# A routing list summed on chip, an output buffer cleared in attention, and rounded token projections with an earlier turn, in a one-core encoder layer

## The chip, the cores and the metric

The kernel runs on one core of a Trainium2 chip. The core has four engines that compute: TensorE (PE in the profile; its weight loads are the row PEld), VectorE (DVE), ScalarE (ACT) and GpSimd (POOL). SyncE (SP) issues DMAs. The metric is the device time of one execution in microseconds, as the median of several.

## The reference

One layer of an encoder over 2,048 tokens of width 1,024, in float32. Cut to what matters here:

```python
h = rms_norm(x, norm_mix_w); proj = h @ w_in          # split by columns:
# z_a (512), gates (16), q_b (8 heads x 64), k_b, v_b (2 heads x 64 each), and delta-net q, k, v
o_a = gdn_group(...)                                   # bidirectional gated delta net
o_b = bidir_gqa_blocks(q_b, k_b, v_b)                  # softmax attention over all tokens
x = x + concat(o_a, o_b) @ w_out
# mixture of experts: best of 4 groups, then the 2 best of its 8 experts
order = argsort(e_flat, stable=True)                   # assignments sorted by expert
dest = pad_start[e_sorted] + (arange(n_assign) - count_start[e_sorted])   # slot of each assignment
x_buf = zeros((n_blocks * 128, D)).at[dest].set(xf[tok_sorted])
y_buf = each block of 128 slots through its expert: (silu(xb @ w_gate[e]) * (xb @ w_up[e])) @ w_down[e]
out = zeros((T, D)).at[tok_sorted].add(y_buf[dest] * gate_sorted)
out = rms_norm(x + out, final_norm_w)
```

There are 64 blocks of 128 slots (an expert's last block may be partly empty, and blocks after the last used one are empty).

## The kernel before

The work is cut into stages, run one after the other with a barrier of all engines between them (class `Stage`). Inside a stage each engine has its own program, and engines wait for one another by semaphores. The order on each engine is the order in which its program is written. Matrix products are mostly done in a rounded format: each float32 operand is split into a rounded part (`..._first`, made by ScalarE) and the rest (`..._rest`, made by VectorE by subtraction), and three products, first by first, first by rest and rest by first, stand for the one.

**Token projections** (`project_tokens`) go over 16 tiles of 128 tokens. For each tile ScalarE takes the sum of squares (L265), VectorE normalizes into `xn` (L313), TensorE turns `xn` by eight transposes into `tp` (L368), VectorE multiplies by the norm weights into `xT` (L317), ScalarE rounds it (L277), and VectorE subtracts (L320). TensorE multiplies it with the weights of z and of q in three products for each of eight slices k (L379, 24 products each), then turns the next tile, and then makes kv and the gates (272 columns) in eight plain float32 products from the unrounded `xT` (L386). `tp` and `pk` exist once, `xT` twice. Weights of z and of q come in one DMA each (L226, L228), are rounded in one operation each (L272) and subtracted in one each (L325). Ahead of the second tile's normalization, VectorE waits for the rope tables and the rows of the q and k norms (L357), all loaded on SyncE's queue behind the weights. GpSimd only issues the stores of `xT`, z, qk and v (L247 to L252).

**Attention** (`attention`) has a short preparing block, in which GpSimd fills `fill_d` with ones and `minus_max` with zeros (L1302, L1303), VectorE then copies from `fill_d`, and VectorE and ScalarE spread the loaded keys into `k_in` (L1317, L1329). The main block runs over 16 tiles. SyncE loads queries and stores outputs for each tile (`tile` in the sync program).

**Routing** (`route`) is one chain of small operations on VectorE. It makes, for all 16 tiles at once, the slot of each assignment, `dest` (L1998, 128 x 32), and then the table of blocks and experts that later engines read (L2000 to L2030). Lines `link(...)` wait for each operation before the next one. Two products on TensorE count the assignments (L2045, L2046). GpSimd writes the list of tokens by slot, `slot_token` in HBM, with 32 indirect DMAs of 128 numbers each, once for each tile and choice (L2057). SyncE clears that list first (L1922) and loads weights of experts 0 and 1 behind (L2079).

**Experts** (`experts`) runs over the used blocks. GpSimd fetches a block's 128 token numbers from `slot_token` (L2218), waits, and gathers the rows (L2221), two blocks ahead. TensorE turns the rows (L2367), ScalarE and VectorE split them and the weights in pieces (L2237, L2316), and TensorE makes gate, up and down (L2379). SyncE first clears the rows of y that belong to unused blocks, in a loop over all 64 blocks with a DMA in 17 of them (L2190 to L2192), and then loads each further expert's weights when the slot is free (L2194 on). After it, `combine` gathers two rows of y for each token.

## Time and profile before

| | us |
|---|---|
| median of 3 runs (3414.48 to 3419.74) | 3414.82 |
| the profiled execution's own time | 3413.58 |
| its span from first to last instruction | 3412.0 |

| engine | busy us | share of the span |
|---|---|---|
| TensorE | 2974.9 | 87% |
| VectorE | 2369.2 | 69% |
| ScalarE | 1915.8 | 56% |
| GpSimd | 539.2 | 16% |

The token stage lasts from 0 to about 302 us, attention from 1329.7, the routing stage from 2385.7 to 2465.2, the experts to about 3336, and the combination to the end. Busy time is a mean over stages with different limits; what matters is which wait ends last in a stage. A row of the timeline gives the start and the length of an instruction, and in brackets how long its engine stood before it and what released it.

### The profile page before, as it was taken

How to read it: one execution, taken by the hardware profiler on the slowest of the kernel's cores; microseconds unless marked ns; L12 is line 12 of the kernel's file. 1: busy time of each engine (PE TensorE's matmuls, PEld its weight loads, DVE VectorE, ACT ScalarE, POOL GpSimd, SP SyncE). 2: the span in 40 equal slices, each digit the busy share in tenths (PEclk: the TensorE clock that was granted, in tenths of full speed). 3: DMA queues.
4: the chain of work that ended last, by engine and by line, in shares of the span. 5: the costliest groups of instructions: out<-in, count | busy, mean ns of one | idle time of the engine just before them, and what ended most of it. 6: DMA issues, size and time to landing. Idle time of an engine off the chain costs nothing. (4 is left out here: it accounts for less than half of the span.)

```text
span 3412.0 us, 51271 instructions
## 1 busy us (share of the span) xinstructions
PE 2974.9 (87%) x16920; PEld 2416.2 (71%) x16920; DVE 2369.2 (69%) x2857; ACT 1915.8 (56%) x2444; POOL 539.2 (16%) x582
## 2 busy tenths in 40 slices
PE   7996999578888886999999998999099999999990
PEld 5774887468887785677777775787078888888870
DVE  4554655455555554888888886554379998999977
ACT  4443454234344443788878877222078887888862
POOL 0110000065555550000000000000411101111103
PEclk9998999789999997999999999999599999999995
DMA  4324122221221113000000001544377799977947
GB/s 147 110 104 145 50 71 93 63 80 62 65 88 62 61 62 106 16 13 19 15 18 18 18 6 49 190 175 147 106 272 252 269 352 397 364 249 290 363 179 308
DMA packets 278484, 465.38 MB, mean 136 GB/s; under 512 B 57205, under 2 KB 131957, under 8 KB 277386
## 3 DMA queue, kind: packets, MB, share of 16 engines
q1 hardware_dynamic: 252186, 378.91, 32.1%
q0 software_dynamic: 19456, 60.87, 5.0%
q10 hardware_dynamic: 6768, 24.64, 1.8%
q8 instruction: 43, 0.70, 0.1%
q14 instruction: 31, 0.25, 0.0%
HBM read 357.40 MB, written 107.00 MB: 136 GB/s over the span
## 5 line engine op out<-in xcount | busy, mean ns | idle before, releaser
L1539 DVE TENSOR_TENSOR probs_rest<-probs,probs_first 128x1024 fp32r<-128x1024 f32 x256 | 313.4, 1224 | 83.8 <-ACT probs_first L1595 82.8
L1589 ACT ACTIVATE probs<-scores_by_key 128x1024 f32<-128x1024 f32 x256 | 262.9, 1027 | 139.8 <-PE scores_by_key L1440 139.7
L1525 DVE TENSOR_REDUCE row_max<-scores_by_query 128x1 f32<-128x1024 f32 x251 | 306.2, 1220 | 24.4 <-PE scores_by_query L1452 23.3
L1595 ACT ACTIVATE probs_first<-probs 128x1024 fp32r<-128x1024 f32 x256 | 271.5, 1060 | 8.2
L2316 DVE TENSOR_TENSOR w_piece_rest<-w_up_slots,w_piece_first 128x2048 fp32r<-128x2048 f32 x94 | 215.5, 2293 | 53.6 <-ACT w_piece_first L2237 53.6
L2237 ACT ACTIVATE w_piece_first<-w_gate_slots 128x2048 fp32r x94 | 180.9, 1924 | 125.3 <-issue 73.0
L2316 DVE TENSOR_TENSOR w_piece_rest<-w_down_slots,w_piece_first 128x2048 fp32r<-128x2048 f32 x94 | 215.1, 2289 | 19.9 <-ACT w_piece_first L2237 18.3
L2316 DVE TENSOR_TENSOR w_piece_rest<-w_gate_slots,w_piece_first 128x2048 fp32r<-128x2048 f32 x94 | 215.5, 2292 | 18.1 <-ACT w_piece_first L2237 15.5
L1462 PE MATMUL pv<-probs_first,v_first 128*65 128x512 f32 x512 | 205.6, 402 | 0.7 <-DVE probs_rest L1539 0.7
L2057 POOL DMA_INDIRECT scratch_slot_token<-token_ids,dest x32 | 32.3, 1010 | 1095.5 <-DVE dest L1998 1082.6
L1464 PE MATMUL pv<-probs_rest,v_first 128*65 128x512 f32 x512 | 202.2, 395 | 0.0
L1463 PE MATMUL pv<-probs_first,v_rest 128*64 128x512 f32 x512 | 201.4, 393 | 0.0
L2237 ACT ACTIVATE w_piece_first<-w_down_slots 128x2048 fp32r x92 | 176.8, 1922 | 34.8 <-PE up_psum L2379 34.3
L1054 DVE TENSOR_TENSOR T_f<-T_f,bank_fb 128x256 f32<-128x256 f32 x80 | 33.7, 421 | 211.5 <-PE bank_fb L1169 155.8
L2237 ACT ACTIVATE w_piece_first<-w_up_slots 128x2048 fp32r x94 | 180.0, 1915 | 0.0
L490 PE MATMUL proj_b<-x_first,w_first 128*128 128x512 f32 x384 | 155.3, 404 | 15.7 <-DVE x_rest L615 15.7
L1452 PE MATMUL scores_by_query<-k_first,q_parts 128*128 128x512 f32 x502 | 161.0, 402 | 5.5 <-DVE row_max L1525 4.2
L1435 PE MATMUL scores_by_key<-q_parts,k_first 128*128 128x512 f32 x512 | 163.0, 399 | 0.0
L1440 PE MATMUL scores_by_key<-q_shift,k_rest 65*128 65x512 f32 x512 | 162.2, 398 | 0.2 <-ACT q_shift L1604 0.2
L2379 PE MATMUL gate_psum<-w_piece_first,rows_T_first 128*128 128x512 f32 x376 | 152.7, 406 | 2.7 <-DVE rows_T_rest L2320 2.7
L2379 PE MATMUL down<-w_piece_first,hidden_T_first 128*128 128x512 f32 x376 | 151.9, 404 | 2.7 <-ACT y_block L2258 2.7
L490 PE MATMUL proj_b<-x_first,w_rest 128*128 128x512 f32 x384 | 151.2, 394 | 0.0
(464 smaller groups left out, 8100.8 us busy)
## 6 DMA issues: line engine op xcount, KB each, us to landing
w_gate_slots<-in_w_gate SPq DMA_DIRECT2D x32, 2048.0 KB, 12.9
w_up_slots<-in_w_up SPq DMA_DIRECT2D x32, 2048.0 KB, 15.8
w_down_slots<-in_w_down SPq DMA_DIRECT2D x32, 2048.0 KB, 9.7
scratch_y<-y_block ACTq DMA_DIRECT2D x47, 512.0 KB, 6.4
scratch_y<-zeros_g SPq DMA_DIRECT2D x17, 512.0 KB, 4.9
x_in<-in_x SPq DMA_DIRECT2D x16, 512.0 KB, 4.0
scratch_xT<-xT_tile POOLq DMA_DIRECT2D x16, 512.0 KB, 4.5
scratch_feat<-features SPq DMA_DIRECT2D x8, 1024.0 KB, 4.2
```

Of the source, the lines that this page charges most:

```text
L490: ins = pe.matmul(out, w[:, b % 2, k, :], x[:, k, c * 512:(c + 1) * 512], start=k == 0 and x is x_first and w is w_first, stop=k == KD - 1 ...
L1435: pe.matmul(st[:, s % S_RING, x, :], k_first[:, un.g, keys], flat(q_parts[:, un.j, group(un.g), :]), start=True, stop=False)
L1462: pe.matmul(out, v_first[:, kt, un.g, :], first, start=kt == 0, stop=False)
L1463: pe.matmul(out[0:ATT_D, :], v_rest[:, kt, un.g, :], first, start=False, stop=False)
L1464: ins = pe.matmul(out, v_first[:, kt, un.g, :], rest, start=False, stop=kt == TILES - 1)
L1525: dve.tensor_reduce(peak[:, un.g, x // 2, x % 2:x % 2 + 1], flat(sweep_place(x % room)[:, :, :]), AX.X, ALU.max).then_inc(peaked.sem, 1)
L1539: dve.tensor_tensor(at_slot(p_rest), at_slot(prob), at_slot(p_first).bitcast(F32), ALU.subtract).then_inc(rest_ready.sem, 1)
L1589: act.activation(pair_of(prob[:, s % P_RING, :, :]), pair_of(st[:, s % S_RING, :, :]), ACT.Exp, scale=SCALE).then_inc(exped.sem, 1)
L1595: act.activation(pair_of(p_first[:, s % P_RING, :, :]), pair_of(prob[:, s % P_RING, :, :]), ACT.Copy).then_inc(first_ready.sem, 1)
L2237: act.activation(w_first[:, place(b, j, x), :], src, ACT.Copy).then_inc(w_rounded, 1)
L2316: dve.tensor_tensor(w_rest[:, at_place, :], src, w_first[:, at_place, :].bitcast(F32), ALU.subtract).then_inc(ready.sem, 1)
L2379: ins = pe.matmul(out, x, w[:, at_place, cols:cols + 512], start=start and n == 0, stop=stop and n == 2)
```

## The change

It has three parts.

1. Token projections. The weights of z and q come and are split in four quarters each (two slices k a quarter), with a semaphore for each quarter; ScalarE rounds three quarters of z before the first tile's `xT`, and VectorE subtracts the first two between the steps of the first tile. kv is made in the rounded form too, 24 products instead of 8; GpSimd makes its two weight parts (one copy, one subtraction over 128 x 2,176 elements) before its stores. The transposes of the next tile move ahead of q's last slice (three products).
2. Clearing. A DMA of 1 MB for each of attention's 16 tiles clears blocks 32 to 63 of y from a zero tile that GpSimd fills at the stage's start. The clearing in the expert stage and what belonged to it go.
3. The routing list. Each assignment's slot is taken apart into block and row; VectorE marks them (token number at the block, one at the row) and TensorE sums 32 products of 128 x 128 by 128 x 64 into a table of tokens by row and block, which stays on chip as `slot_tokens`. The 32 scatters go, and so does the fetch of each block's list: GpSimd copies a column of the table.

The diff, cut to its core:

```diff
+        kv_first, kv_rest = sb("w_kv_first", [P, KD, NK], F32R), sb("w_kv_rest", [P, KD, NK], F32R)
+        CHUNKS = 4
+        KC = KD // CHUNKS
+        some = lambda c: slice(c * KC, (c + 1) * KC)
...
-                sp.dma_start(w_zq[:, :, Z0:Q0], w[:, :, C_Z:C_GATES]).then_inc(z_weights_in, 16)
+                for c in range(CHUNKS):
+                    sp.dma_start(w_zq[:, some(c), Z0:Q0], w[:, some(c), C_Z:C_GATES]).then_inc(zq_in[0][c], 16)
                 load(0, 1)
-                sp.dma_start(w_zq[:, :, Q0:K0], w[:, :, C_ATT:C_ATT + GDN_W]).then_inc(q_weights_in, 16)
+                for c in range(CHUNKS):
+                    sp.dma_start(w_zq[:, some(c), Q0:K0], w[:, some(c), C_ATT:C_ATT + GDN_W]).then_inc(zq_in[1][c], 16)
...
             @block.gpsimd
             def _(pool):
+                pool.wait_ge(weights_in, 32)
+                pool.tensor_copy(kv_first[:, :, :], w_kv[:, :, :]).then_inc(kv_rounded, 1)
+                pool.wait_ge(kv_rounded, 1)
+                pool.tensor_tensor(kv_rest[:, :, :], w_kv[:, :, :], kv_first[:, :, :].bitcast(F32), ALU.subtract).then_inc(kv_ready, 1)
...
                 row_stats(0, 0)
-                round_weights(0)
+                for c in range(CHUNKS - 1):
+                    round_weights(0, c)
                 round_xT(0, 0)
-                round_weights(1)
+                round_weights(0, CHUNKS - 1)
+                for c in range(CHUNKS):
+                    round_weights(1, c)
...
-                def normalize(i, j):
+                def normalize(i, j, first=False):
...
                     dve.tensor_scalar(xn[:, j, :], x_in[:, j, :], stat[:, j, 2:3], None, ALU.mult).then_inc(normed[j], 1)
+                    if first:
+                        rest_of_weights(0, 0)
...
                                       ALU.mult).then_inc(xT_ready[j], 1)
+                    if first:
+                        rest_of_weights(0, 1)
...
-                normalize(0, 0)
-                for n in range(2):
-                    rest_of_weights(n)
+                normalize(0, 0, True)
+                for c in range(2, CHUNKS):
+                    rest_of_weights(0, c)
+                for c in range(CHUNKS):
+                    rest_of_weights(1, c)
...
                     for n, out in enumerate((pz, pq)):
-                        pe.wait_ge(w_ready, n + 1)
                         pe.wait_ge(*(taken if n else z_ready).last(i, j))
                         for k in range(KD):
+                            if k % KC == 0:
+                                pe.wait_ge(w_ready, n * CHUNKS + k // KC + 1)
                             for x, w in ((xT_first, w_first), (xT_first, w_rest), (xT_rest, w_first)):
                                 ins = pe.matmul(out[:, :], x[:, j, k, :], w[:, k, n * GDN_W:(n + 1) * GDN_W],
                                                 start=k == 0 and x is xT_first and w is w_first, stop=k == KD - 1 and x is xT_rest)
+                            if n == 1 and k == 6 and not last:
+                                transposes(*following(i, j))
                         ins.then_inc(projected[j], 1)
-                    if not last:
-                        transposes(*following(i, j))
-                    pe.wait_ge(weights_in, 32)
+                    pe.wait_ge(kv_ready, 1)
                     for k in range(KD):
-                        ins = pe.matmul(pk[:, :], xT[:, j, k, :], w_kv[:, k, :], start=k == 0, stop=k == KD - 1)
+                        for x, w in ((xT_first, kv_first), (xT_first, kv_rest), (xT_rest, kv_first)):
+                            ins = pe.matmul(pk[:, :], x[:, j, k, :], w[:, k, :], start=k == 0 and x is xT_first and w is kv_first, stop=k == KD - 1 and x is xT_rest)
...
                 @block.gpsimd
                 def _(pool):
+                    pool.memset(zeros[:, :], 0.0).then_inc(zeros_set, 1)
                     pool.memset(fill[:, :], 1.0).then_inc(filled, 1)
...
+                    sp.dma_start(dr["y"].rearrange("(t a p) w -> t p a w", p=P, a=2)[bass.ds(i * 2 + (j + N_BLOCKS // 4), 1)].rearrange("o p a w -> (o p) a w"),
+                                 zeros[:, :].unsqueeze(1).broadcast_to([P, 2, D_MODEL])).then_inc(zeroed, 16)
+
+                sp.wait_ge(zeros_set, 1)
...
+                sp.wait_ge(zeroed, 16 * (N_BLOCKS // 4))
...
-                sp.dma_start(dr["slot_token"], dr["c_slot0"]).then_inc(cleared, 16)
...
-                dve.tensor_copy(dest[:, :, :], col[:, 0:TOP_K, :]).then_inc(marks["dest"], 1)
+                link(dve.tensor_copy(dest[:, :, :], col[:, 0:TOP_K, :]))
+                flat = lambda x: x.rearrange("p k t -> p (k t)")
+                link(ts(slot_int[:, 0, :], flat(dest[:, :, :]), 7, None, ALU.logical_shift_right))
+                own.mark(ts(slot_int[:, 1, :], flat(dest[:, :, :]), P - 1, None, ALU.bitwise_and))
+                own.wait()
+                link(dve.tensor_copy(slot_part[:, :, :], slot_int[:, :, :]))
+                marked = in_block[:, :, :, :].rearrange("p k t b -> p (k t) b")
+                link(tt(marked, slot_part[:, 0, :].unsqueeze(2).broadcast_to([P, ROWS, N_BLOCKS]),
+                        iota[:, 0:N_BLOCKS].unsqueeze(1).broadcast_to([P, ROWS, N_BLOCKS]), ALU.is_equal))
+                for k in range(TOP_K):
+                    own.mark(tt(in_block[:, k, :, :], in_block[:, k, :, :], along(tokens[:, :], N_BLOCKS), ALU.mult))
+                own.wait()
+                for k in range(TOP_K):
+                    half = slice(k * TILES, (k + 1) * TILES)
+                    tt(in_row[:, half, :], slot_part[:, 1, half].unsqueeze(2).broadcast_to([P, TILES, P]),
+                       iota[:, :].unsqueeze(1).broadcast_to([P, TILES, P]), ALU.is_equal).then_inc(marks["rows"], 1)
...
-                link(ts(eb[:, 3:4], incl[0:1, N - 1:N], -16.0, 16.0 * N_BLOCKS, ALU.mult, ALU.add))
-                link(dve.tensor_copy(table[:, BT_STORES, 0:4], eb[:, 0:4]))
+                link(dve.tensor_copy(table[:, BT_STORES, 0:3], eb[:, 0:3]))
+                dve.wait_ge(placed, 1)
+                link(dve.tensor_copy(slot_tokens[:, :], by_slot[:, :]))
...
-            @block.gpsimd
-            def _(pool):
-                pool.wait_ge(cleared, 16)
-                pool.wait_ge(marks["dest"], 1)
-                n = 0
-                for t in range(TILES):
-                    for k in range(TOP_K):
-                        if n >= 2:
-                            pool.wait_ge(scattered[n % 2], 16 * (n // 2))
-                        pool.indirect_dma_start(dr["slot_token"], bass.IndirectOffsetOnAxis(ap=dest[:, k, t:t + 1], axis=0),
-                                                tokens[:, t:t + 1], None).then_inc(scattered[n % 2], 16)
-                        n += 1
-                for x in range(2):
-                    pool.wait_ge(scattered[x], 16 * (n // 2))
+                for k in range(TOP_K):
+                    pe.wait_ge(marks["rows"], k + 1)
+                    for t in range(TILES):
+                        n = k * TILES + t
+                        ins = pe.matmul(by_slot[:, :], in_row[:, n, :], in_block[:, k, t, :], start=n == 0, stop=n == ROWS - 1)
+                ins.then_inc(placed, 1)
...
-                last = last_block(sp)
-                sp.wait_ge(zeros_set, 1)
-                with sp.Fori(0, N_BLOCKS) as b:
-                    with sp.If(b >= last + 1):
-                        sp.dma_start(tile_rows(dr["y"], b).rearrange("p (a w) -> p a w", w=ZW),
-                                     zeros[:, :].unsqueeze(1).broadcast_to([P, D_MODEL // ZW, ZW])).then_inc(zeroed, 16)
...
-                def gather(b, j, k):
+                def gather(b, j):
                     if not early(b, 2):
                         pool.wait_ge(*turned.now(b - 2))
-                    pool.dma_start(ids[:, j, :], tile_rows(dr["slot_token"], b)).then_inc(ids_in[j], 16)
-                    pool.wait_ge(ids_in[j], k)
+                    pool.tensor_copy(ids[:, j, :], slot_tokens[:, at_block(b)]).then_inc(ids_ready.sem, 1)
+                    pool.wait_ge(*ids_ready.now(b))
                     pool.sem_inc(passed, 1)
                     pool.indirect_dma_start(rows[:, j, :], None, dr["h2"], bass.IndirectOffsetOnAxis(ap=ids[:, j, :], axis=0)).then_inc(gathered[j], 16)
                 for b in range(2):
-                    gather(b, b, 16)
-                block_loop(pool, last_block(pool), lambda b, j: gather(b + 1, 1 - j, of_parity(b + 1, 1 - j)))
+                    gather(b, b)
+                block_loop(pool, last_block(pool), lambda b, j: gather(b + 1, 1 - j))
```

How the instructions move on three engines. In the token stage, on TensorE, after q's products of slice 6 (`proj_q`); before:

```order
L379 MATMUL proj_q<-w_zq_first,xT_first 128x512
L379 MATMUL proj_q<-w_zq_rest,xT_first 128x512
L379 MATMUL proj_q<-w_zq_first,xT_rest 128x512
L368 MATMUL transposed<-ident_a,xn 128x128 x8
L386 MATMUL proj_kv<-w_kv,xT_tile 128x272 x8
```

And now, at the same place:

```order
L389 MATMUL transposed<-ident_a,xn 128x128 x8
L400 MATMUL proj_q<-w_zq_first,xT_first 128x512
L400 MATMUL proj_q<-w_zq_rest,xT_first 128x512
L400 MATMUL proj_q<-w_zq_first,xT_rest 128x512
L408 MATMUL proj_kv<-w_kv_first,xT_first 128x272
L408 MATMUL proj_kv<-w_kv_rest,xT_first 128x272
L408 MATMUL proj_kv<-w_kv_first,xT_rest 128x272
```

The transposes have moved ahead of three q products, and the eight kv products have become 24 (the last three rows, eight times).

In the routing stage, on VectorE, from `dest` (slots) to the table of blocks; before:

```order
L1998 CAST dest<-columns_f 128x32
L2000 TENSOR_TENSOR block_compare<-blocks_upto,iota 1x2048
L2002 TENSOR_REDUCE block_expert<-block_compare 1x64
L2003 TENSOR_SCALAR block_expert<-block_expert 1x64
L2004 CAST block_expert_int<-block_expert 1x64
```

And now:

```order
L2032 CAST dest<-columns_f 128x32
L2035 TENSOR_SCALAR slot_int<-dest 128x32
L2036 TENSOR_SCALAR slot_int<-dest 128x32
L2038 CAST slot_part<-slot_int 128x64
L2040 TENSOR_TENSOR block_marked<-slot_part,iota 128x2048
L2043 TENSOR_TENSOR block_marked<-block_marked,token_ids 128x1024 x2
L2047 TENSOR_TENSOR row_marked<-slot_part,iota 128x2048 x2
L2050 TENSOR_TENSOR block_compare<-blocks_upto,iota 1x2048
```

Eight operations stand between `dest` and the table's first comparison.

On GpSimd, from the end of the routing stage into the experts; before:

```order
L2057 DMA scratch_slot_token<-token_ids,dest 8320x1 x32
L1916 UNCONDITIONAL_BRANCH
L55 ISA
L2212 UNCONDITIONAL_BRANCH
L2218 DMA row_tokens<-scratch_slot_token 128x1
L2221 DMA rows<-scratch_h,row_tokens 128x1024
```

And now, from the end of attention's preparing block on:

```order
L1314 UNCONDITIONAL_BRANCH
L55 ISA x3
L2243 UNCONDITIONAL_BRANCH
L2249 COPY row_tokens<-slot_tokens 128x1
L2252 DMA rows<-scratch_h,row_tokens 128x1024
```

The scatters are gone, and the gather stands behind a copy instead of a DMA.

## Rows read from the trace of the kernel before

**Rows 1.** Stretches: start:end, length, busy us of each engine, PEclk, DMA share, GB/s.

```profile
44.60:287.50 242.90, 239.94 (x1072) 191.58 (x1072) 137.44 (x222) 100.34 (x161) 37.36 (x60) 1.00 0.29 99
1348.00:2100.00 752.00, 743.31 (x3388) 524.70 (x3388) 644.96 (x631) 590.67 (x630) 0.00 (x0) 0.99 0.07 21
...
2520.00:2560.00 40.00, 39.51 (x187) 32.62 (x186) 35.25 (x21) 31.89 (x23) 4.35 (x4) 1.00 1.04 379
...
2415.00:2425.00 10.00, 0.00 (x0) 0.00 (x0) 8.03 (x29) 0.00 (x0) 7.39 (x7) 0.50 0.01 0
```

**Rows 2.** Timeline, second tile of the token stage: start, length, engine, line, operation.

```profile
44.66 0.50 PE L379 MATMUL proj_z<-w_zq_first,xT_first 128*128 128x512 f32 x1 [0.20 <-DVE xT_rest L320]
...
56.01 1.04 PE L368 MATMUL transposed<-ident_a,xn 128*128 128x128 f32 x8
56.88 3.83 PE L386 MATMUL proj_kv<-w_kv,xT_tile 128*128 128x272 f32 x16
57.26 1.23 DVE L317 TENSOR_TENSOR xT_tile<-transposed,norm_mix_cols 128x1024 f32<-128x1024 f32 x1 [4.14 <-PE transposed L368]
...
60.97 0.50 PE L379 MATMUL proj_z<-w_zq_first,xT_first 128*128 128x512 f32 x1 [0.26 <-DVE xT_rest L320]
```

**Rows 3.** Timeline, start of the token stage, three engines' rows one after another.

```profile
12.02 1.22 DVE L317 TENSOR_TENSOR xT_tile<-transposed,norm_mix_cols 128x1024 f32<-128x1024 f32 x1 [2.08 <-PE transposed L368]
...
38.69 0.16 DVE L311 RECIPROCAL stat_a<-stat_a 128x1 f32<-128x1 f32 x1 [11.77 <-DMA rope_sin<-c_sin]
...
9.41 5.52 SPq L230 DMA_DIRECT2D w_kv<-in_w_in  x1
...
22.40 0.77 PE L379 MATMUL proj_z<-w_zq_first,xT_first 128*128 128x512 f32 x1 [10.42 <-issue]
...
27.66 0.50 PE L379 MATMUL proj_z<-w_zq_first,xT_first 128*128 128x512 f32 x1
...
39.70 1.10 PE L368 MATMUL transposed<-ident_a,xn 128*128 128x128 f32 x8 [3.35 <-DVE xn L313]
```

**Rows 4.** One line's own view: the 16-column load of kv's weights (L230), issue to landing.

```profile
DMA to landing us min/median/max: 13.8/13.8/13.8
```

**Rows 5.** GpSimd's groups: line, operation, shapes, count, busy us, mean ns, idle before.

```profile
L922 POOL TENSOR_TENSOR q_grown_f<-q_channels,grow_f 128x512 f32<-128x512 f32 x16 | 20.7, 1292 | 0.0
...
L1302 POOL MEMSET fill_d<- 128x2048 f32 x1 | 1.8, 1805 | 48.0 <-POOLq L56 48.0
```

**Rows 6.** Timeline, start of attention, VectorE.

```profile
1335.68 1.23 DVE L1329 COPY k_in<-k_raw 128x2048 f32<-128x2048 f32 x1 [1.32 <-DMA k_raw<-scratch_qk]
```

**Rows 7.** Timeline, end of the stage before routing, and the routing stage.

```profile
2380.87 3.62 PE L1862 MATMUL router<-w_router,h_T 128*128 128x36 f32 x16 [1.11 <-ACT h_T L1744]
...
2385.73 1.28 ACT L2035 ACT_TABLE_LOAD   x1 [1.00 <-PEq L56]
...
2413.40 2.27 DVE L2000 TENSOR_TENSOR block_compare<-blocks_upto,iota 1x2048 f32<-1x2048 f32 x1
...
2423.77 0.16 DVE L2030 CAST block_table<-block_expert 1x4 int32<-1x4 f32 x1
...
2458.58 0.97 POOL L2057 DMA_INDIRECT scratch_slot_token<-token_ids,dest  x1 [1.16 <-DMA scratch_slot_token<-token_ids,dest]
2465.20 0.34 SPq L2187 DMA_DIRECT2D ident_g<-c_ident  x1
```

**Rows 8.** Timeline, head of the expert stage.

```profile
2465.71 0.58 POOL L2218 DMA_DIRECT2D row_tokens<-scratch_slot_token  x1 [6.16 <-POOLq L56]
...
2468.99 0.98 POOL L2221 DMA_INDIRECT rows<-scratch_h,row_tokens  x1 [2.70 <-DMA row_tokens<-scratch_slot_token]
...
2477.83 0.80 PE L2379 MATMUL gate_psum<-w_piece_first,rows_T_first 128*128 128x512 f32 x1 [2.37 <-DVE rows_T_rest L2320]
...
2498.17 24.77 SPq L2192 DMA_DIRECT2D scratch_y<-zeros_g  x17
```

**Rows 9.** Waits of the expert stage: who waited for whom, us in total, times, longest.

```profile
POOL row_tokens L2218 <- PE rows_turned L2367: 515.8, 46, 16.9
```

55 lines of the change are left out of this document (27 added, 28 removed).

## The prediction

> **What bounds the kernel now.** I first read the table of stretches [rows 1]: for each stretch it gives how long each engine worked. In the token stage TensorE works 239.9 of 242.9 us, in most of attention 743.3 of 752, and in the expert stage 39.5 of 40. In these stages only work on TensorE's own path can be saved, and anything put on another engine is free as long as it is not late. The change touches three places, so I then read, in order of time, one tile of the token stage [rows 2], that stage's start [rows 3], the start of attention [rows 6], and the routing stage with the head of the experts [rows 7, 8]. There, TensorE stands still, and the time is a chain of small steps on other engines: that is where most can be won.
>
> **Part 1a, token projections in steady state.** In a tile TensorE does 48 products of 512 columns from 44.66 to 56.01, so 11.35 us or 0.236 us each, then eight transposes, then kv in 3.83 us (16 instructions of 0.239 us), and the next tile's z starts at 60.97: a period of 16.31 us [rows 2]. A chain runs beside kv: the transposes end (their successor starts at 56.88), VectorE multiplies into xT (1.23 us), ScalarE rounds, VectorE subtracts, and z follows 4.09 us after 56.88, having stood 0.26 us for that subtraction. So kv and the chain are nearly balanced, and the chain is the longer: a shorter kv alone would bring nothing. The change moves the transposes ahead of the last three q products, 3 x 0.236 = 0.7 us, and the whole chain goes with them. Now these 0.7 us and kv stand beside the chain.
>
> The new kv is 24 products of 272 columns in the rounded form. No row shows such a product. Bounds: from below 0.111 us, an instruction of eight transposes (0.87 us from 56.01 to 56.88, 128 columns) [rows 2]; from above 0.236 us, the same kind with 512 columns. The time goes with the columns: 272/512 of 0.236 is 0.125 us, which I take, so kv takes 3.0 us. Then 0.7 + 3.0 = 3.7 us, less than the chain's 4.09 us. The chain sets the period and stays so up to (4.09 - 0.7)/24 = 0.141 us a product. The period becomes 16.31 - 0.7 = 15.6 us. There are 14 such periods, -9.8 us, and the last tile, with no successor, has kv alone: 3.83 - 3.0 = -0.8 us. Sum **-10.6 us**. Other waits keep their cover: xn of the next tile is ready well before its transposes (VectorE waited 4.14 us for the transposes in the row at 57.26), and 0.7 of those 4.14 us is used up.
>
> The Trainium skill ("TensorE: Matmul & The Clock Gate", Back-to-back issue gap) gives an isolated product N/2.4 GHz plus 2.5 ns, 0.116 us for 272 columns and 0.216 us for 512. The trace has 0.236 us for the latter, so the row is used. By the page kv would take 2.8 us, and the chain would still set the period.
>
> **Part 1b, its start.** Weights in quarters let z of tile 0 start sooner: now it starts at 22.40, after the rounding and the subtraction of all of z's weights. xT of tile 0 is made at 12.02 + 1.22 = 13.24; with quarters, one piece of 1,024 elements (about 1.2 us) and xT's rest (1.2 us) follow on VectorE, so z can start near 15.7, 6.7 us earlier. But this is not what the next tile waits for. VectorE stands until 38.69 for the last rope load (11.77 us of waiting) before it may normalize tile 1, and TensorE turns tile 1 at 39.70 [rows 3]. The loads keep their bytes and order, six more DMA instructions come before the rope loads (0.34 us each where nothing backs up, as SyncE's at 2465.20 [rows 7]), and the queue is backed up already (the 16-column load took 5.52 us to issue [rows 3]), so the rope's landing moves by 0 to 2.0 us; I take 0.5. What becomes late next: TensorE now finishes q's first seven steps near 29 us and stands some 10 us before the transposes. Before z at 22.40 it had stood 10.42 us, and its first twelve products came at half pace, 0.44 us each (the 1.2 GHz level), until 27.66. At 39.70, after 3.35 us of standing, the transposes took 1.10 us, full pace [rows 3]. At half pace for 5.3 us from 39.70: transposes 1.9 us, three q products 1.3, nine kv products at 0.25, then fifteen at 0.125, ending at 46.9 instead of z's start at 44.66: +2.2 us. Sum **+2.7 us**, bounds 0 and +6 (rope 2 us late, and the store of tile 0's xT, late on GpSimd, falling among the rope loads, 1 to 2 us).
>
> The same skill page (What's actually happening) says that idle TensorE falls back to 1.2 GHz and needs work to rise again, and so speaks against this move. The row at 22.40 agrees; without it the start would cost 0.5 us.
>
> GpSimd makes kv's two parts first: 2,176 elements copied, then subtracted. It can start when the 16-column load lands, 9.41 + 13.8 = 23.2 us [rows 3, 4]. The subtraction has a near row, 1.29 us for 512 elements, so 5.5 us; the copy lies between the memset's 0.88 ns an element (1.9 us) and the same 2.5 ns (5.5 us) [rows 5]. Ready by 31 to 35 us, 37 with late loads; TensorE needs it at 42.9. Cost 0. Queued behind it on GpSimd are the stores of tile 0's xT and z, whose buffers are needed only at tile 2 and at z of tile 1, near 57 us. Part 1 in all: **-7.9 us**.
>
> **Part 2, clearing y.** Added: 16 DMAs of 1 MB in attention, one a tile, while the DMA engines are busy 0.07 of the time [rows 1]. SyncE issues each after the query loads and the store of its tile, and its next load is wanted a tile later. The cover is attention's product time; cost 0, bound +0.5 us a tile if TensorE did feel it. A memset of 1,024 elements on GpSimd (half of 1.8 us) comes ahead of the fill on which VectorE's casts wait. VectorE then waited 1.32 us for k_raw [rows 6], so 0.9 us fits. Removed: SyncE's loop over 64 blocks and its 17 DMAs until 2522.9 [rows 8], behind which the loads of expert 2 stood. TensorE stands 0.5 us in 2520 to 2560 with these late loads [rows 1], so at most that is won. Sum **0**.
>
> **Part 3a, the routing list.** Removed: 32 scatters, the last issued at 2458.58; the next stage starts at 2465.20 [rows 7]. VectorE had been done with the table at 2423.77 + 0.16 = 2423.93. Added on VectorE between dest and the table, whose first comparison now starts at 2413.40: dest's wait, two shifts and a copy of 32 or 64 elements, some 0.2 us each as the table's last, 0.9 us; one comparison over 2,048 elements, 2.27; two products over 1,024, about 1.2 each; two comparisons over 2,048, 2.25 each; 10.1 us in all. One small table operation goes. So the first half of the marks is ready at 2421.2, the second at 2423.4, and the table at 2433.8.
>
> TensorE then does 32 plain products of 64 columns, two instructions each (as kv's eight are 16). The near row is the router's: 16 instructions of 36 columns in 3.62 us, 0.226 us each, at the 1.2 GHz level [rows 7]. 64 x 0.226 = 14.5 us gives 2435.7. From below: half pace for 5.3 us as at the start, then about 0.12 us each, gives 2431.7. VectorE's final copy (0.2 us) waits for the later of the two, so it ends between 2434.0 and 2435.9; I take 2435. Entering the routing stage ScalarE stood 1.00 us from its last work to its first [rows 7], so the experts start at 2436.0 instead of 2465.2: **-29.2 us**. The weights of experts 0 and 1, which they need, had landed: DMA share is 0.01 from 2415 on [rows 1]. **What is late next** is TensorE's sum or VectorE's table, nearly at the same time.
>
> **Part 3b, the experts' head.** GpSimd issued the fetch of the token list at 2465.71 and could issue the gather at 2468.99, having waited 2.70 us; TensorE's first gate product at 2477.83 hangs on it through transposes and rounding [rows 8]. The copy on chip takes about 0.1 us and its wait 0.1 to 0.3, so the gather is issued about 3.0 us sooner. VectorE and ScalarE have only the first gate piece to do there and are free. **-3.0 us**. Later gathers are two blocks ahead: GpSimd waited 515.8 us in all for TensorE [rows 9], so nothing more is won.
>
> **Sum.** -10.6 + 2.7 + 0 - 29.2 - 3.0 = -40.1 us. The span of 3412.0 becomes 3371.9, and the profiled execution (3413.58, 1.58 more) 3373.5. The median is 1.24 above that execution, so the forecast is about **3375 us**.
>
> **Rivals.**
> *kv becomes TensorE's own bound.* If the 272-column product took the 0.236 us of 512 columns, kv would be 5.7 us and the period 0.7 + 5.7 - 4.09 = 2.3 us above the forecast: 14 x 2.3 + 2.7 = 35 us lost, **3410 us**; in between, nothing up to 0.141 us a product and in proportion from there. For it: each product has its own weight load. Against: transposes with such a load came every 0.11 us. Chance 0.07.
> *Slower than before.* If the rounded product at 272 columns ran like the plain one, two instructions of 0.239 us, kv would be 11.5 us: 14 x (0.7 + 11.5 - 4.09) + 8.5 = 122 us lost, about **3497 us**. It decides from about 0.25 us a product on, where the 40 us are eaten. Against: 512-column products of the same form take 0.236 us. Chance 0.02.
> *Attention feels the clearing*, 16 x 0.5 = 8 us: **3383 us**. For it: TensorE is full there. Against: DMA share 0.07. Chance 0.05.
> *The rope loads land sooner* in the new queue, and the earlier z counts: up to 6.7 + 2.7 us, **3366 us**. For it: the queue is full of small pieces and its order shifts. Against: nothing ahead of them is removed. Chance 0.05.
> *The routing stage does not shrink*, since the stage's start hangs on something else: the only other candidate is the weights, long landed; **3404 us**, chance 0.01.
>
> **How the numbers follow.** The forecast has 0.80. Its own bounds: start 0 to +6 around +2.7, routing -28.3 to -30.2, expert head and late loads -2.5 to -4, kv -9 to -11.5; together about 3370 to 3381. The range 3366 to 3386 adds the third and fourth rival and leaves out about 0.1. A measurement of this kernel tells 0.2%, 7 us, from no change. Only the 3497 case is slower by more; within 7 us lies a 3410 case with further losses: faster 0.96, same 0.02, slower 0.02.
>
> **What the profile after will show.** Period of tiles in the token stage 15.6 us and kv products near 0.125 us apart; a wait of TensorE of about 0.4 us for xT's rest each tile. z of tile 0 near 15.7 us, tile 1's transposes still near 39.7 and slow. No zero writes in the expert stage, and loads of expert 2 soon after 2450. From dest to the next stage's first DMA 22.5 us instead of 51.7; first gather 0.5 us after that DMA. The prediction is wrong if the sum of marks takes far over 14 us, if kv products are over 0.141 us apart, or if the tile after the first starts over 4 us late.

## The result and the profile after

| | before | after |
|---|---|---|
| median us | 3414.65 (4 runs, 3410.68 to 3419.74) | 3363.73 (4 runs, 3360.74 to 3367.56) |
| ratio | | 0.9851, 95% interval 0.9834 to 0.9868 |
| span of the profiled execution | 3412.0 | 3362.5 |

The change brings 50.9 us; 40 were forecast. The time lies 2.3 us below the forecast's range. The table gives where it went, by the first instruction of each stage on SyncE:

| stage, us | before | after | difference | forecast |
|---|---|---|---|---|
| token projections | 302.1 | 292.6 | -9.5 | -7.9 |
| features (code unchanged) | 352.8 | 345.9 | **-6.9** | 0 |
| delta-net (unchanged) | 675.2 | 676.1 | +0.9 | 0 |
| attention | 791.2 | 791.3 | 0 | 0 |
| output mix (unchanged) | 264.4 | 263.3 | -1.1 | 0 |
| routing | 79.5 | 50.4 | -29.1 | -29.2 |
| experts and combination | 946.8 | 942.9 | -3.9 | -3.0 |

The routing stage came out as worked out. The surprise is the features stage, in which no line was changed.

**A tile of the token stage.** Timeline of the changed kernel, the second tile, which answers to [rows 2]:

```profile
56.25 1.04 PE L389 MATMUL transposed<-ident_a,xn 128*128 128x128 f32 x8
...
57.51 1.23 DVE L334 TENSOR_TENSOR xT_tile<-transposed,norm_mix_cols 128x1024 f32<-128x1024 f32 x1 [2.96 <-PE transposed L389]
...
57.83 0.29 PE L408 MATMUL proj_kv<-w_kv_first,xT_first 128*128 128x272 f32 x1
...
58.85 1.06 ACT L289 ACTIVATE xT_first<-xT_tile 128x1024 fp32r<-128x1024 f32 x1 [6.65 <-DVE xT_tile L334]
...
60.71 0.29 PE L408 MATMUL proj_kv<-w_kv_first,xT_rest 128*128 128x272 f32 x1
...
61.23 0.50 PE L400 MATMUL proj_z<-w_zq_first,xT_first 128*128 128x512 f32 x1 [0.23 <-DVE xT_rest L339]
```

The 24 kv products start 0.125 us apart ((60.71 - 57.83)/23). z comes after a wait for xT's rest, 4.18 us behind the end of the transposes (their successor starts at 57.05). The transposes of the following tile start at 71.86, 15.61 us behind these.

**Its start**, which answers to [rows 3], two engines' and GpSimd's rows in order of time:

```profile
15.46 0.80 PE L400 MATMUL proj_z<-w_zq_first,xT_first 128*128 128x512 f32 x1 [3.66 <-DVE xT_rest L339]
...
24.32 4.86 POOL L254 TENSOR_TENSOR w_kv_rest<-w_kv,w_kv_first 128x2176 fp32r<-128x2176 f32 x1
...
38.32 0.16 DVE L326 RECIPROCAL stat_a<-stat_a 128x1 f32<-128x1 f32 x1 [16.10 <-DMA rope_sin<-c_sin]
39.33 1.97 PE L389 MATMUL transposed<-ident_a,xn 128*128 128x128 f32 x8 [11.37 <-DVE xn L328]
...
41.95 0.63 PE L400 MATMUL proj_q<-w_zq_first,xT_rest 128*128 128x512 f32 x1
42.37 0.43 PE L408 MATMUL proj_kv<-w_kv_first,xT_first 128*128 128x272 f32 x1
...
43.35 0.29 PE L408 MATMUL proj_kv<-w_kv_first,xT_rest 128*128 128x272 f32 x1
...
45.73 0.39 PE L400 MATMUL proj_z<-w_zq_first,xT_first 128*128 128x512 f32 x1
```

z of tile 0 starts 6.9 us sooner, and TensorE then stands 11.37 us: VectorE waits for the rope load, as forecast. The transposes, q's last products and the first kv products run at half pace (the 1.2 GHz level), and z of tile 1 starts at 45.73 instead of 44.66. kv's weight parts are ready at 29.2 (24.32 + 4.86), long before TensorE wants them.

**Routing**, which answers to [rows 7]; the last row but one is GpSimd's copy of the list, in place of [rows 8]'s fetch:

```profile
2397.33 2.29 DVE L2040 TENSOR_TENSOR block_marked<-slot_part,iota 128x2048 f32<-128x2048 f32 x1
...
2402.05 4.50 DVE L2047 TENSOR_TENSOR row_marked<-slot_part,iota 128x2048 f32<-128x2048 f32 x2
2404.40 13.92 PE L2102 MATMUL slot_tokens_sum<-block_marked,row_marked 128*128 128x64 f32 x64 [17.59 <-DVE row_marked L2047]
...
2415.97 0.16 DVE L2079 CAST block_table<-block_expert 1x3 int32<-1x3 f32 x1
2418.43 0.23 DVE L2081 CAST slot_tokens<-slot_tokens_sum 128x64 int32<-128x64 f32 x1 [2.30 <-PE slot_tokens_sum L2102]
2419.60 0.34 SPq L2227 DMA_DIRECT2D ident_g<-c_ident  x1
2419.63 0.18 POOL L2249 COPY row_tokens<-slot_tokens 128x1 int32<-128x1 int32 x1 [1102.47 <-POOLq L56]
2420.73 1.05 POOL L2252 DMA_INDIRECT rows<-scratch_h,row_tokens  x1 [0.92 <-POOL row_tokens L2249]
```

TensorE's sum takes 13.92 us (14.5 forecast) and ends 2.3 us after VectorE's table. The gather follows the stage's first DMA by 1.1 us, instead of 3.8 us before: 2.7 us sooner, where 3.0 were forecast.

**Features.** ScalarE rounds each of 12 blocks of weights when it has landed. The waits of the block's tile, w_blk, in the kernel before:

```profile
  DMA w_blk<-in_w_in: 65.1, 6
...
DMA to landing us min/median/max: 3.7/7.2/8.3
```

and after:

```profile
  DMA w_blk<-in_w_in: 59.1, 6
...
DMA to landing us min/median/max: 3.6/6.6/8.1
```

### The profile page after: what moved, and what is told of

It is laid out like the page before. It is cut to its first block and busy times, and to the rows that moved or that the text cites. A ratio compares the mean times of both kernels' runs of the same rounds, so it can differ in the third digit from the quotient of the medians.

```text
span 3362.5 us, 51330 instructions
## 1 busy us (share of the span) xinstructions
PE 2978.0 (89%) x17112; PEld 2432.0 (72%) x17112; DVE 2380.3 (71%) x2870; ACT 1917.0 (57%) x2450; POOL 574.4 (17%) x553
## 5 line engine op out<-in xcount | busy, mean ns | idle before, releaser
L2249 POOL COPY row_tokens<-slot_tokens 128x1 int32 (+1 forms) x48 | 50.6, 1055 | 1712.0 <-POOLq L56 1102.5
```

## Experiments

Two theories stood at first. **T1**: the features stage differs from run to run and the change has no part in it. **T2**: the token stage's change shortens it.

### The parts one by one

Each kernel is put together from the two: `a_alone` is before with the changed `project_tokens`; `b_alone` has only the clearing moved, `c_alone` only the routing list; `no_a` has both of these and the old `project_tokens`.

```diff
 # a_alone, against before
-                        ins = pe.matmul(pk[:, :], xT[:, j, k, :], w_kv[:, k, :], start=k == 0, stop=k == KD - 1)
+                        for x, w in ((xT_first, kv_first), (xT_first, kv_rest), (xT_rest, kv_first)):
...
 # b_alone, against before, in experts
-                with sp.Fori(0, N_BLOCKS) as b:
...
 # c_alone, against before
-                    pool.dma_start(ids[:, j, :], tile_rows(dr["slot_token"], b)).then_inc(ids_in[j], 16)
+                    pool.tensor_copy(ids[:, j, :], slot_tokens[:, at_block(b)]).then_inc(ids_ready.sem, 1)
```

> Part 1 alone (token projections): before with the changed token stage, everything else as before. The forecast gave it -7.9 us. In the trace of the changed kernel the token stage is 9.5 us shorter and the features stage after it, whose code is the same, 6.9 us shorter too. Theory T1 (the features stage differs from one profile to the next, by when its weight blocks land, and the change has no part in it): 3414.7 - 9.5 = about 3405 us, and the features stage is 336 or 329 us long without regard to the token stage. Theory T2 (the changed token stage shortens the features stage): 3414.7 - 16.4 = about 3398 us, and features takes near 346 us instead of 353 in this kernel, while it keeps 353 in the three beside it.

> Part 2 alone: y's last 32 blocks are cleared in attention (16 transfers of 1 MB), and the loop over blocks at the experts' head is gone. Forecast: 0, from nothing felt in attention and at most 0.5 us won in the experts: 3414 to 3415 us. Rival (attention feels each transfer by 0.5 us): 3423 us, with attention 8 us longer. If the clearing at the experts' head had held the expert weights back, the experts stage would be shorter by a microsecond or more: 3413 us.

> Part 3 alone: the routing list by products on chip, taken by the gathers from on-chip memory; the clearing stays at the experts' head and the token stage is as before. Forecast: -29.2 in routing and -3.0 at the experts' head, 3414.7 - 32.2 = 3382.5 us. If the features stage gets shorter by layout alone (no token-list array in device memory any more), T2 in another form: 3375 us, with features near 346 us.

> The changed kernel with the token stage of before (Parts 2 and 3 without Part 1). T1: 3363.7 + 9.5 = 3373 us by this profile's stages if its features stage is still short, 3380 us if it is long. T2 (Part 1 brings 16.4 us with the features stage): 3380 us, with features near 353 us in this kernel and in the other two that keep the old token stage.

| kernel | median us (before beside it: 3413.23) | ratio, 95% | token stage | features | routing | experts and combination |
|---|---|---|---|---|---|---|
| before | | | 302.1 | 352.8 | 79.5 | 946.8 |
| a_alone | 3392.09 | 0.9928, 0.9915 to 0.9942 | 292.2 | 345.3 | 77.3 | 945.7 |
| b_alone | 3410.11 | 0.9985, 0.9975 to 0.9994 | 303.5 | 355.4 | 78.3 | 942.2 |
| c_alone | 3380.49 | 0.9894, 0.9879 to 0.9909 | 303.3 | 357.8 | 50.6 | 943.8 |
| no_a | 3382.76 | 0.9909, 0.9894 to 0.9924 | 301.7 | 357.2 | 50.7 | 940.5 |
| after | 3363.73 | 0.9851, 0.9834 to 0.9868 | 292.6 | 345.9 | 50.4 | 942.9 |

T1 falls. The features stage takes 353 to 358 us in the four kernels with the old token stage and 345.3 and 345.9 us in the two with the new one. The three parts alone add up to 56.9 us and the whole change brings 50.9; the intervals, 3 to 6 us either way for each, cover that. Part 1 alone is worth 21 us, more than twice its own stage's 9.9. Part 3 alone brings 32.7 us, as forecast (32.2). Part 2 alone brings 3.1 us, where 0 was forecast. In its profile the experts are 4.6 us shorter, and 3.4 of these stand in their first three blocks. Stretches there of the kernel before (20 to 70 us after the stage's start; columns as in [rows 1]):

```profile
2485.20:2505.20 20.00, 16.46 (x69) 12.62 (x68) 15.72 (x9) 14.46 (x11) 2.05 (x2) 0.91 0.38 123
2505.20:2520.20 15.00, 14.81 (x72) 12.11 (x71) 12.59 (x7) 11.56 (x9) 1.53 (x2) 1.00 1.00 333
2520.20:2535.20 15.00, 15.00 (x72) 12.49 (x71) 12.41 (x8) 12.55 (x9) 0.56 (x1) 1.00 1.04 343
```

and the same stretches of b_alone:

```profile
2489.50:2509.50 20.00, 16.44 (x79) 12.82 (x77) 16.90 (x10) 15.92 (x12) 2.07 (x2) 1.00 0.39 132
2509.50:2524.50 15.00, 15.00 (x70) 12.32 (x69) 13.78 (x9) 12.10 (x10) 1.53 (x2) 1.00 0.69 225
2524.50:2539.50 15.00, 15.00 (x74) 12.52 (x73) 13.84 (x8) 11.88 (x9) 1.55 (x2) 1.00 0.73 262
```

Without the 17 clearing writes the DMA share is 0.7 instead of 1.0, and TensorE has 223 products in these 50 us instead of 213, ten of them in the stretch where the granted clock is 1.00 instead of 0.91. The transposes of `hidden` (`hidden_turned`), once a block, show what each is worth. In the kernel before they start 33.56, 53.27, 71.67 and 89.42 us after the stage's start, in b_alone at 32.83, 50.58, 68.30 and 85.99. So the second and third blocks take 19.71 and 18.40 us with the writes, and 17.75 and 17.72, like all later ones, in b_alone. no_a and the changed kernel, without the writes but with 0.91 in that stretch, take 19.4 and 17.7; c_alone, with both, takes 20.7 and 18.4. Of the 3.4 us some 1 goes with the writes, 1.6 with the clock, and 0.7 falls in the first block; why the clock did not fall in b_alone's profile stays open.

### What shortens the features stage

The profile shows it block by block. Up to 177 to 179 us after the stage's start the kernel before is not behind the changed one; then the stores of features by token begin (1 MB each), and a weight load follows each, five times. Timeline of the kernel before, the first such block:

```profile
479.26 1.83 SPq L449 DMA_DIRECT2D w_blk<-in_w_in  x1
...
487.53 1.06 ACT L533 ACTIVATE w_first<-w_blk 128x1024 fp32r<-128x1024 f32 x1 [8.92 <-DMA w_blk<-in_w_in]
...
491.96 1.83 PE L501 MATMUL to_tokens<-ident_b,silu_out 128*128 128x128 f32 x8 [2.27 <-ACT silu_out L549]
```

The load lands 8.27 us after its issue; ScalarE's rounding stands ahead of its silu, and TensorE waits 2.27 us for that. The transfers in 478.6 to 488.6 us, in 40 slices (GB/s), and the queues:

```profile
GB/s 0 0 0 0 35 289 293 293 291 291 287 291 289 291 231 272 233 209 217 199 236 320 346 342 340 410 270 45 0 0 8 8 10 12 0 0 0 0 0 0
...
q8 instruction: 1, 0.02, 0.7%
```

The bulk is through after 28 slices. Then 0.5 us of nothing and 1 us at 8 to 12 GB/s: a few last packets of the load. One packet of an instruction queue of 0.02 MB lies in this stretch, at 484.8 to 485.3 us, inside the load. Its 0.7% of 16 engines' 10 us is 1.1 us of one engine, near to the 1.4 us by which the load is late (below); that it was the same engine that had the late packets is not shown. There is one such packet in nearly every block of weights, and a block is some 258 of TensorE's instructions long (129 matmuls and 129 weight loads in the row below). In the changed kernel it falls 2 to 5 us ahead of the store. **Theory F**: TensorE's instructions are fetched in pieces of fixed size. One more or fewer instruction ahead of this stage shifts where each fetch falls in a block, and a fetch inside the load makes a last part of it late. The rounded kv adds 16 instructions (24 matmuls and 24 weight loads in place of 16 and 16) to each of the four copies of a tile in the program (two in the loop, two behind it): 64.

This can be tried without the change:

```diff
 # pad_before, against before (pad_after, against after: 192)
+                for _ in range(64):
+                    pe.sem_inc(pad, 1)
                 transposes(0, 0)
                 rounds(pe, None, tile)
```

> The kernel before, with 64 semaphore increments (on a semaphore nobody waits for) at the start of TensorE's program in the token stage, where TensorE stands for its first input anyway. They compute nothing; they move all of TensorE's later instructions 64 places further on, as Part 1 does (its rounded kv products are 64 instructions more). Theory F (the fetch of TensorE's instructions): in the features stage the four long waits for a weight block are long because one packet of the instruction queue falls among that block's load; 64 places move it out of the load. Expected: weight block landings of 6.8 us instead of 8.3, features stage near 346 us instead of 353 to 358, token stage 302 to 303, time 3413 - 9 = 3404 us (3402 to 3408). Rival (the changed token stage shortens features in another way, by its queue or its memory layout): features stays at 353 to 358 us, 3413 us.

> The changed kernel with 192 such increments at the same place: with the 64 instructions of Part 1 this makes 256, one whole block of the instruction fetch, so that the fetches fall as in the kernel before. Theory F: the features stage goes back to 353 to 358 us (from 345.9), the long waits for a weight block to 8.9 us each (from 7.45), the time to 3363.7 + 7 to 11 = 3371 to 3375 us. Rival: features stays near 346 us and the time at 3364 us.

| kernel | median us | before beside it | token stage | features |
|---|---|---|---|---|
| pad_before | 3407.62 (ratio 0.9976, 0.9967 to 0.9985) | 3416.34 | 301.1 | **345.8** |
| pad_after | 3383.74 (ratio 0.9908, 0.9893 to 0.9922) | 3416.34 | 305.3 | **353.7** |

64 instructions that do nothing make the kernel before 8.7 us faster, and a whole block of 256 brings the longer stage back. The time of pad_after is higher than expected for another reason: the increments take time on TensorE. Its first transposes start at 35.05 us instead of 9.85, and the token stage is 12.7 us longer. Of 20 us lost, 7.8 are the features stage. In pad_before the first transposes start at 15.33 instead of 10.04 us, but tile 1 waits for the rope load anyway. A barrier stands between this and the features stage.

All fourteen profiles agree. In the five with the long stage (352.8 to 357.8 us: before, b_alone, c_alone, no_a, pad_after) the fetch lies 4 to 6.5 us behind the issue of the load, and TensorE stands 1.97 to 2.47 us in 24 of the 25 blocks. In the nine with the short stage (345.0 to 347.5 us) it lies 2 to 6 us ahead of the load, and TensorE stands 0.76 to 1.09 us in all 45. The one exception is pad_after's first block: a fetch 6.0 us behind the issue of a load that lands after 6.85, and 0.84 us of standing. b_alone, c_alone and no_a have their first fetch at the same place within 0.5 us, and stand 2.27 to 2.47 us. So not every fetch inside a load makes it late, and what decides that was not found.

The same block in pad_before, timeline:

```profile
479.80 1.83 SPq L452 DMA_DIRECT2D w_blk<-in_w_in  x1
...
486.66 1.06 ACT L536 ACTIVATE w_first<-w_blk 128x1024 fp32r<-128x1024 f32 x1 [7.50 <-DMA w_blk<-in_w_in]
...
491.09 1.06 PE L504 MATMUL to_tokens<-ident_b,silu_out 128*128 128x128 f32 x8 [0.86 <-ACT silu_out L552]
```

and its transfers from 479.37 to 489.37 us, in which no instruction packet lies:

```profile
GB/s 0 0 0 18 276 293 291 291 293 289 285 291 293 240 256 246 213 215 207 211 277 324 338 352 354 332 107 2 0 0 0 0 0 0 0 0 0 0 0 0
```

The load lands in 6.86 us, without the late packets: 1.4 us sooner. But this block gets shorter by 2.5 us. The rest is TensorE's clock. 5 us from the transposes on, first in the kernel before, after 2.27 us of standing:

```profile
491.90:496.90 5.00, 4.94 (x19) 4.33 (x20) 4.46 (x4) 4.98 (x21) 0.00 (x0) 0.66 0.51 210
```

then in pad_before, after 0.86 us:

```profile
491.00:496.00 5.00, 4.91 (x26) 4.23 (x27) 4.43 (x4) 4.98 (x21) 0.00 (x0) 1.00 0.51 210
```

The same time is full in both, with 19 matmuls at a granted clock of 0.66 and 26 at 1.00. The whole block, from one load's issue to the next, before:

```profile
479.26:508.71 29.45, 27.18 (x129) 22.64 (x129) 15.82 (x17) 14.40 (x46) 0.00 (x0) 0.94 0.28 90
```

and in pad_before (the next issue is at 506.77):

```profile
479.80:506.73 26.93, 25.76 (x130) 21.16 (x129) 15.73 (x17) 14.40 (x46) 0.00 (x0) 1.00 0.31 98
```

Not every block pays for the clock. In the kernel before, TensorE stands 2.27, 1.99, 2.22, 2.04 and 2.32 us in the five blocks, and only the first and the third have the lower clock behind it. The second block's 5 us from the transposes on, and the whole of it:

```profile
521.10:526.10 5.00, 4.93 (x26) 4.26 (x27) 4.45 (x4) 4.98 (x21) 0.00 (x0) 1.00 0.51 210
508.71:536.84 28.13, 25.83 (x130) 21.24 (x129) 15.73 (x17) 14.40 (x46) 0.00 (x0) 1.00 0.30 94
```

Against pad_before the four blocks between loads are longer by 2.5, 1.2, 2.4 and 1.0 us, and the stretch from the fifth load to the stage's end by 1.5: 8.5 us. The stretch ahead of the first is 1.5 us shorter, which leaves the stage's 7.0. In pad_after the lower clock follows 2.04 us of standing and does not follow 2.19 and 2.20. So the length of the standing alone does not settle it; what does stays open.

### The start and the period of the token stage

`rope_late` moves one wait of VectorE behind its first normalization; `turn5` and `turn7` move the transposes; `best` has the first two together.

```diff
 # rope_late, against after
-                dve.wait_ge(rope_in, 16 * (2 + NH))
                 rounds(dve, own, tile)
...
                         normalize(*following(i, j))
+                    dve.wait_ge(rope_in, 16 * (2 + NH))
                     dve.wait_ge(*taken.now(i, j))
 # turn5 and turn7, against after
-                            if n == 1 and k == 6 and not last:
+                            if n == 1 and k == 5 and not last:   # turn7: k == 7
```

> The changed kernel, but VectorE waits for the rope tables only after it has normalized the next tile, right ahead of its own use of them. The forecast's reason for the start of the token stage was that the rope load gates tile 1's transposes, so that an earlier z of tile 0 brings nothing. If that is so, tile 1's transposes (39.3 us) come near 28 us, in the last quarter of q's products, and z of tile 1 near 33 to 35 us instead of 45; the rope work of tile 0 on VectorE then delays tile 2 somewhat, and the token stage is 6 to 11 us shorter: 3353 to 3358 us. Rival (tile 1 waits for something else that lands as late, its weights of kv or TensorE's half pace): less than 2 us shorter, 3362 to 3364 us.

> The changed kernel with the next tile's transposes one slice of q (three products, 0.7 us) earlier. By the forecast's working the chain from the transposes over VectorE, ScalarE and VectorE to z (4.09 us) sets the period of 15.61 us, with TensorE standing about 0.4 us a tile. Then this move takes the chain out, kv's products become the bound, and the period is 15.2 us: 14 x 0.4 = 5.5 us shorter, about 3358 us. Rival (TensorE's own products are the bound already, or xn isn't ready that early): 0, about 3364 us.

> The changed kernel with the next tile's transposes back behind all of q's products, ahead of kv, as before the change; kv's products stay in the rounded form. The forecast says that the chain from the transposes to z (4.09 us) sets the period and that a shorter kv alone brings nothing: period 16.31 us again instead of 15.61, token stage 14 x 0.7 = 9.8 us longer than in the changed kernel, 302.4 us, time 3373.5 us. Rival (kv's products were what bounded the period): 15.6 us stays, 3364 us.

> The changed kernel with both moves of the token stage that each gained alone: the wait for the rope tables behind the normalization of the next tile (3350.4 us alone) and the next tile's transposes one slice of q earlier (5.4 us of the token stage alone). They act at different places, the start and the steady state, so they should add up: token stage 284.5 - 5.4 = 279 us, time 3345 us. Rival: with a period of 15.2 us the rope work of tile 0, late on VectorE, holds the second or third tile back and eats part of it: 3347 to 3350 us.

| kernel | median us | token stage | against the changed kernel's 292.6 | expected stage |
|---|---|---|---|---|
| rope_late | 3350.43 | 284.5 | -8.1 | -6 to -11 |
| turn5 | 3357.96 | 287.2 | -5.4 | -5.5 |
| turn7 | 3370.32 | 301.2 | +8.6 | +9.8 |
| best | 3347.43 (ratio 0.9810, 0.9796 to 0.9825) | 278.9 | -13.7 | -13.6 |

The stage lengths of all four follow the forecast's working. Two medians don't quite: `rope_late` lies below its 3353 to 3358 us, and `best` above its 3345, where the rival of a late rope work (3347 to 3350) stood; its stage has the full sum of both moves. In `rope_late` tile 1's transposes come at 27.80 us instead of 39.33, and the next wait is tile 2's. Timeline of `best`:

```profile
27.30 1.03 PE L388 MATMUL transposed<-ident_a,xn 128*128 128x128 f32 x8
...
38.61 0.82 DVE L354 TENSOR_TENSOR rope_products<-qk_raw 128x640 f32<-128x640 f32 x1 [6.46 <-DMA rope_sin<-c_sin]
...
46.31 1.13 PE L388 MATMUL transposed<-ident_a,xn 128*128 128x128 f32 x8 [3.73 <-DVE xn L328]
...
63.01 1.04 PE L388 MATMUL transposed<-ident_a,xn 128*128 128x128 f32 x8
```

VectorE still waits for the rope load, but now TensorE loses 3.73 us to it and not 11.37. `best` has the lowest median, 16.3 us below the changed kernel's. Against the kernel before, run beside each, it can't be told from `rope_late`: 0.9810 (0.9796 to 0.9825) and 0.9811 (0.9799 to 0.9824). In `turn7` z waits for the chain with a much shorter kv beside it, timeline:

```profile
55.65 1.04 PE L389 MATMUL transposed<-ident_a,xn 128*128 128x128 f32 x8
...
60.63 0.50 PE L400 MATMUL proj_z<-w_zq_first,xT_first 128*128 128x512 f32 x1 [0.92 <-DVE xT_rest L339]
...
71.96 1.04 PE L389 MATMUL transposed<-ident_a,xn 128*128 128x128 f32 x8
```

The period is 16.31 us again (71.96 - 55.65); the stage grows by 1.2 us less than expected, 0.9 of it because the rope load landed sooner in this profile. So the rounding of kv brings nothing without the earlier turn, and the two bring 0.7 us a tile together. The earlier turn without the rounded kv was not run. `turn5` says where this ends: its period is 15.12 us (transposes at 56.20 and 71.32), and no wait stands ahead of z any more. With the chain out of the way TensorE's own work bounds the tile.

One thing is left over: `rope_late` gains 13.3 us in the median and 8.1 in its stage. Its profile has 5 us less in the delta-net stage (671.1 us, best 671.7, the other twelve profiles 674.6 to 681.7), whose code is the same in all. That was not followed up.

### Which of sum and table ends the routing stage

```diff
 # half_sum, against after
-                    for t in range(TILES):
+                    for t in range(k, TILES, 2):
```

> The changed kernel, but the routing stage's sum of marks takes every second product only (32 instructions instead of 64), so the token list holds half of its entries and its output is not the reference's. The forecast put TensorE's sum and VectorE's table nearly level at the end of the stage; in the trace the sum ends 2.3 us after the table. So the sum 7 us shorter gives only 2.3 us: routing stage 48.2 us instead of 50.4, time 3361.4 us. Rival (the sum alone sets the end): 7 us, 43.4 us and 3357 us.

The list lacks half of its entries. The routing stage took 48.2 us, 2.2 less than with all products; 3358.83 us in the median, 4.9 less (its profile's span, 3364.3 us, is longer: the delta-net stage took 681.7 us in it). Timeline:

```profile
2408.76 7.09 PE L2102 MATMUL slot_tokens_sum<-block_marked,row_marked 128*128 128x64 f32 x32 [17.59 <-DVE row_marked L2047]
...
2420.32 0.16 DVE L2079 CAST block_table<-block_expert 1x3 int32<-1x3 f32 x1
2420.51 0.23 DVE L2081 CAST slot_tokens<-slot_tokens_sum 128x64 int32<-128x64 f32 x1
```

Now the copy follows the table at once. 6.8 us off the sum give 2.2: the table is next, as forecast.

### Clearing twice as much

```diff
 # clear_twice, against after
+                    for first in (N_BLOCKS // 4, 0):
+                        sp.dma_start(... [bass.ds(i * 2 + (j + first), 1)] ...)
```

> The changed kernel with twice the clearing in attention: a second transfer of 1 MB a tile, over y's first 32 blocks, which the experts write later anyway. The forecast has attention feel nothing of the clearing (DMA engines 7% busy, TensorE full): attention stays at 791.3 us and the time at 3364 us. Rival (TensorE or the loads feel each transfer, by up to 0.5 us): attention 8 us longer, 3372 us.

3363.90 us (4 runs) against 3363.73; attention 791.9 us against 791.3, and 790.2 to 792.0 in all profiles. With 2 MB a tile attention feels nothing that these runs can tell.

## Why the prediction was wrong, and where it was right

**The step that failed** is one that the sum doesn't have. "Part 1 in all: -7.9 us" counts the token stage and takes what follows it as unchanged. Part 1's 64 more instructions of TensorE moved the fetches of its instructions out of the weight loads of the features stage, and that was worth 6.9 us in the profile (9.9 us against the mean of the four kernels with the old placement, 355.8 us). The pads show it in both directions. This alone carries 3375 to 3368 or 3365. The trace of before had all of the pieces: five loads that land after 7.8 to 8.3 us, one packet of the instruction queue in each, 2.0 to 2.3 us of standing, and a lower clock behind two of them. The prediction has no term for them and gives no reason for that, other than that the change doesn't touch the stage. And the sign was luck: another number of instructions could have moved fetches into loads.

The Trainium skill ("Runtime: NRT & Kernel Launch", Instruction fetch mechanics) says that instructions come in blocks of 256 by a DMA queue of the sequencer's own, and calls the cost of crossing a block "mostly hidden". The trace agrees on the block: one packet of 0.02 MB about every 27 us, or some 258 instructions, and 64 + 192 instructions restore the old placement. Where the fetch falls outside the loads no cost shows; the five loads with a fetch inside land 1.0 to 1.4 us later in the kernel before than in pad_before.

**Three terms were mis-sized.** *Start of the token stage*, +2.7 us, came out as +1.1: z of tile 1 is 1.1 us later, not 2.2, since half pace lasted to 43.1 us and not to 45.0 (39.70 + 5.3). The rope load landed 0.4 us sooner, not 0.5 later. With 14 periods at -0.7 (-9.8) and the last tile's -0.8 this gives the measured -9.5. That rope gates tile 1 was right, and `rope_late` shows it. *Part 2*, "Sum 0": `b_alone` gains 3.1 us (0.06 to 0.25%). The bound of 0.5 us counted only TensorE's standing in 2520 to 2560; the blocks that the writes and the lower clock made longer lie between 2485 and 2540. *Experts' head*, -3.0: the first gather comes 2.7 us sooner, since it follows the stage's first DMA by 1.1 us and not 0.5, and the first block's transposes of `hidden` only 1.8 us sooner (c_alone: 31.75 us after the stage's start, against 33.56). That c_alone's whole stage is 3.0 us shorter (943.8 against 946.8) is in part chance: before's code of this stage took 945.7 in a_alone.

**Right:** kv at 0.125 us a product; the chain as the bound of the period; the rounded kv worth nothing without the turn; attention not feeling the clearing; the routing stage at -29.2, with its sum and its table in the forecast order and 2.3 us apart. Of the rivals, the one with the rope loads sooner gave 3366 us, near to the result, but for another reason than the one that acted.

## What to carry to other kernels

A stage that no edit touches can change with the number of instructions ahead of it. Before a change of the instruction count, look in each later stage for loads that are waited for and for packets of the instruction queue inside them; where a stage moves for no reason, pad the stream to test it. And where two paths run level, shorten the longer first: rounding kv was worth nothing until the transposes came earlier, and one step further they were worth 5.4 us more of the stage. Look for a wait that stands ahead of work that doesn't need it: one line moved behind the next tile's normalization brought 8 us of its stage.

## What the runs showed of the hardware

- A fetch of TensorE's instructions inside a load of 512 KB made the load's landing 1.4 us later (8.27 against 6.86 us). In 24 of 25 blocks with a fetch there TensorE stood 1.97 to 2.47 us, in 45 blocks without 0.76 to 1.09; the 25th stood 0.84.
- Behind 2.27 us of standing TensorE's clock was 0.66 over 5 us, behind 0.86 us it was 1.00. But behind 1.99, 2.04 and 2.32 us in the same profile it was 1.00 too. A load 1.0 to 1.4 us late cost its block 2.4 to 2.5 us with the lower clock and 1.0 to 1.5 without.
- A semaphore increment on TensorE takes 0.154 us: 128 more of them in pad_after than in pad_before put the first transposes 19.72 us later (35.05 against 15.33).
- GpSimd's copy of 128 numbers takes 0.18 us where its source is fixed, and 1.13 us where it is worked out at run time. The view of its tile in the changed kernel shows both, minimum and median (4 instructions have a fixed source, 44 not):

```profile
L2249 POOL COPY row_tokens<-slot_tokens x48: 183/1134/1145, 2419.6 to 3221.7; 128x1 int32 x44, 128x1 int32<-128x1 int32 x4
```
